# A hybrid encoder layer on eight cores: u and y loaded back in two loads each, decays on ScalarE, another order of the mixing work, three weight units loaded early

## The diff under test

u is stored in DRAM by frame step, channel and chunk, in pieces of 512 bytes, and its channels are put in another order on the host, so that each pair of blocks is loaded by one DMA with pieces of 4 KB. y is loaded by one DMA for each two blocks. The decays are made by ScalarE, two sets ahead, the first two during the first block's output product. Three own units go to other places and are loaded during that output product, after its steps 40, 43 and 46. MIX_ORDER is another. The host's permutation of weights and biases is left out below.

```diff
...
 AT = {u: n for n, u in enumerate(OWN_UNITS)}
-OWN_SLOTS = 12
+OWN_SLOTS, OWN_EARLY = 12, 3
 MIX_ORDER = [(what, int(i)) for what, i in (step.split() for step in """
-    pool 0, pool 1, pool 2, pool 3, gate 0, gate 1, gate 2, gate 3, states 0, ends 0, states 1, gate 4, ends 1, y 0, states 2, gelu 0,
-    gate 5, ends 2, y 1, states 3, gelu 1, gate 6, ends 3, y 2, gelu 2, gate 7, gate 8, y 3, gelu 3, gate 9, gate 10, gate 11,
-    gate 12, gate 13, gate 14, gate 15""".split(","))]
+    pool 0, pool 1, pool 2, pool 3, gate 0, states 0, gate 1, gate 2, ends 0, states 1, gate 3, gate 4, ends 1, y 0, states 2, gelu 0,
+    gate 5, gate 6, gate 7, ends 2, y 1, states 3, gelu 1, gate 8, gate 9, gate 10, ends 3, y 2, gelu 2, gate 11, gate 12, gate 13,
+    y 3, gelu 3, gate 14, gate 15""".split(","))]
...
         taps_dram = scratch("taps_dram", (4, P, 2 * P))
-        u_dram = scratch("u_dram", (4, P, T))
+        u_dram = scratch("u_dram", (4, L, P, K))
         y_dram = scratch("y_dram", (4, P, 8 * OWN))
...
         table = [view(big, 20480, T_END), view(ring, 4096, T_END), view(big, 12288, T_END), view(x_reg, 4096, T_END)]
-        dec, yv = view(tb_, 0, PJ, K), view(tb_, 512, 2, 8 * OWN)
+        dec, yv = view(tc_, 0, 2, PJ, K), view(tb_, 512, 2, 8 * OWN)
         hw, hfin = view(tb_, 784, 2, PJ, OWN + 1), view(tb_, 928, 2, NPAIR)
...
         own_w = [view(r, at, UNIT) for r, at in slot_at]
+        own_early = [view(gates_reg, 0, UNIT), view(gates_reg, UNIT, UNIT), view(ring, 8192, UNIT)]
         slot_free = [4] * 8 + [U_END] * 4
...
         y_stored = [sem(f"y_stored{j}") for j in range(4)]
...
         w_own_loaded = [sem(f"w_own_loaded{i}") for i in range(OWN_SLOTS)]
...
         def u_split(j, k):
             return w_at(N_STEP + 2 * STEPS + 2 * j + k // KT, k % KT)
+        def own_place(u):
+
+            if u < OWN_EARLY:
+                return own_early[u], w_own_loaded[OWN_SLOTS - OWN_EARLY + u], 16
+            turn, i = divmod(u - OWN_EARLY, OWN_SLOTS)
+            return own_w[i], w_own_loaded[i], 16 * (turn + 1 + (i >= OWN_SLOTS - OWN_EARLY))
+
...
             w = NZ if what == "pool" else N
-            pe.wait_ge(w_own_loaded[u % OWN_SLOTS], 16 * (u // OWN_SLOTS + 1))
+            place, loaded, count = own_place(u)
+            pe.wait_ge(loaded, count)
             if u == 3:
...
                 z = z_own[:, k, :] if what == "pool" else own_only(z_own[:, k, :])
-                mm = nc.tensor.matmul(out if what == "pool" else by_frame(out, OWN), own_w[u % OWN_SLOTS][:, k * P:(k + 1) * P], z,
+                mm = nc.tensor.matmul(out if what == "pool" else by_frame(out, OWN), place[:, k * P:(k + 1) * P], z,
                                       start=(k == 0), stop=(k == DT - 1))
...
                 act.wait_ge(m_out, n + 1)
-                act.dma_start(u_dram[n % 4, :, cols(n // 4)], u_half[n % 4]).then_inc(u_stored[n % 4], 16)
+                frames = slice(SB * (n // 4), SB * (n // 4) + SB)
+                act.dma_start(u_dram[n % 4, frames].rearrange("s p k -> p s k"), by_frame(u_half[n % 4], K)).then_inc(u_stored[n % 4], 16)
             elif n < 12:
...
             both = ((x_reg, 2048), (raw_reg, 0))[pair]
-            dst = view(*both, 16, K)
-            src = u_dram.rearrange("j (g c) t -> c (j g) t", c=GC)[:, 8 * first:8 * first + 16]
-            for s in range(L):
-                sp.dma_start(dst[GC * s:GC * s + GC], src[:, :, s * K:(s + 1) * K]).then_inc(ur_loaded[pair], 16)
+            src = u_dram.rearrange("j s (c g) k -> (s c) j (g k)", g=8)
+            sp.dma_start(view(*both, 2, 8 * K), src[:, first:first + 2]).then_inc(ur_loaded[pair], 16)
...
             pe.wait_ge(table_loaded[j], 16)
-            pe.wait_ge(ur_loaded[j // 2], 16 * L)
+            pe.wait_ge(ur_loaded[j // 2], 16)
             if j:
...
             st.sync()
-            st.do(tt(dec[:, :, :], m8_[:, now].unsqueeze(2).broadcast_to([P, PJ, K]),
-                     mask[:, :].unsqueeze(1).broadcast_to([P, PJ, K]), ALU.mult))
             dve.wait_ge(e_mm, j + 1)
...
             flat = lambda x: x.rearrange("p q k -> p (q k)")
-            st.do(nc.vector.tensor_tensor_scan(flat(r2), flat(dec), flat(r1), 0.0, ALU.mult, ALU.add))
-            st.do(nc.vector.tensor_tensor_scan(flat(r4), flat(dec), flat(r3), 0.0, ALU.mult, ALU.add))
+            dve.wait_ge(dec_made, PJ * (j + 1))
+            st.do(nc.vector.tensor_tensor_scan(flat(r2), flat(dec[:, j % 2]), flat(r1), 0.0, ALU.mult, ALU.add))
+            st.do(nc.vector.tensor_tensor_scan(flat(r4), flat(dec[:, j % 2]), flat(r3), 0.0, ALU.mult, ALU.add))
+
+        def act_dec(act, j):
+
+            if j < 2:
+                act.wait_ge(hid_made, hid_count(HT - 1, 1))
+            else:
+                act.wait_ge(hb_ready, j - 1)
+            for p in range(PJ):
+                nc.scalar.activation(dec[:, j % 2, p, :], mask[:, :], ACT.Copy, scale=m8_[:, PJ * j + p:PJ * j + p + 1]).then_inc(dec_made, 1)
...
             sp.wait_ge(pe_block, U_END)
-            src = y_dram.rearrange("j (t c) (g k) -> g c (j t) k", c=GC, k=OWN)
-            for g in range(8):
-                dst = y_own[GC * g:GC * g + GC].rearrange("p j (t k) -> p (j t) k", t=L)
-                sp.dma_start(dst[:, L * j0:L * j1], src[g, :, L * j0:L * j1]).then_inc(y_loaded, 16)
-
+            src = y_dram.rearrange("j (t c) (g k) -> (c g) (j t) k", c=GC, k=OWN)
+            dst = y_own.rearrange("p j (t k) -> p (j t) k", t=L)
+            sp.dma_start(dst[:, L * j0:L * j1], src[:, L * j0:L * j1]).then_inc(y_loaded, 16)
...
         def wait_unit(pe, u):
-            pe.wait_ge(w_own_loaded[u % OWN_SLOTS], 16 * (u // OWN_SLOTS + 1))
-            return own_w[u % OWN_SLOTS]
+            place, loaded, count = own_place(u)
+            pe.wait_ge(loaded, count)
+            return place
         POOL_BANK = lambda m: C[m // 3][:, (m % 3) * N:(m % 3 + 1) * N]
...
                 pe.wait_ge(m_scaled, 28)
-                pe.wait_ge(y_loaded, 16 * 16)
+                pe.wait_ge(y_loaded, 16 * 2)
             if m >= 2:
...
         def sp_own(sp, first, end):
             for u in range(first, end):
-                if u < OWN_SLOTS:
-                    sp.wait_ge(pe_block, slot_free[u])
+                place, loaded, _ = own_place(u)
+                i = u - OWN_EARLY
+                if u < OWN_EARLY:
+                    for n in ("T1", "T3", "T2", "T4"):
+                        sp.wait_ge(hid_stored[n], 16 * PAIRS)
+                elif i < OWN_SLOTS - OWN_EARLY:
+                    sp.wait_ge(pe_block, slot_free[i])
+                elif i < OWN_SLOTS:
+                    sp.wait_ge(pe_block, U_END + i - (OWN_SLOTS - OWN_EARLY) + 1)
                 else:
                     sp.wait_ge(pe_block, U_END + u - OWN_SLOTS + 1)
-                sp.dma_start(own_w[u % OWN_SLOTS], a["w_own"][u]).then_inc(w_own_loaded[u % OWN_SLOTS], 16)
+                sp.dma_start(place, a["w_own"][u]).then_inc(loaded, 16)
         PREP = (("sp", sp_[:, :]), ("b", braw_[:, :]), ("c", cc.rearrange("p c j g -> p (c j g)")), ("valid", valid[:, :]))
...
                         store_hidden(sp, PAIRS - 1, n)
+                if t in (40, 43, 46):
+                    sp_own(sp, (t - 40) // 3, (t - 40) // 3 + 1)
                 for b, first in ((0, 24), (1, 45)):
...
                         sp.dma_start(xres[b][:, t - first, :], a["x"][b, :, t - first, :]).then_inc(x_back[b], 16)
-            sp_own(sp, 0, 6)
+            sp_own(sp, 3, 6)
             sp_table(sp, 0)
-            sp_own(sp, 6, 8)
+            sp_own(sp, 6, 11)
             sp_ur(sp, 0)
             sp_table(sp, 1)
-            sp_own(sp, 8, 9)
+            sp_own(sp, 11, 12)
             sp_ur(sp, 1)
             sp_table(sp, 2)
-            sp_own(sp, 9, 12)
+            sp_own(sp, 12, 15)
             sp_table(sp, 3)
-            sp_own(sp, 12, 19)
+            sp_own(sp, 15, 22)
             sp_load_y(sp, 0, 2)
-            sp_own(sp, 19, 24)
+            sp_own(sp, 22, 28)
             sp_load_y(sp, 2, 4)
-            sp_own(sp, 24, len(OWN_UNITS))
+            sp_own(sp, 28, len(OWN_UNITS))
             sp.wait_ge(hb_ready, 4)
...
             sp.wait_ge(pooled, 4)
...
             for n, (first, end) in enumerate(PIECES[1]):
...
                 sp.dma_start(y_out[:, first:end, :], h_own[:, first:end, :]).then_inc(y_stored_out, 16)
...
             sp.wait_ge(y_stored_out, 16 * len(PIECES[1]))
...
                     prime_root(act, 2)
+                if t in (24, 26):
+                    act_dec(act, t // 2 - 12)
                 if t in (46, 47):
...
                     act_store_y(act, i)
+                elif kind == "ends" and i < 2:
+                    act_dec(act, i + 2)
             for m in range(DT):
...
```

(36 more changed lines are left out.)

## The computation

```python
proj = z @ p["w_in"] + p["b_in"]
u_ssm = proj[..., :D_SSM]                      # 512 channels, 32 groups of 16
u_pool = proj[..., D_SSM:D_SSM + D_POOL]
g_ssm, g_pool = split(sigmoid(proj[..., D_SSM + D_POOL:]))
# state-space branch: s_t = A s_(t-1) + B u_t per group, 64 complex states, by a scan over time
y = Re(C s) + d_skip * u ;  y = gelu(y) ;  a, g = split(y @ w_glu + b_glu) ;  y_ssm = a * sigmoid(g)
merged = g_ssm * y_ssm + g_pool * y_pool
h = h + rms_norm(merged @ p["w_out"], p["mix_post_g"])
```

## Baseline

| | before |
|---|---|
| time, median of 3 runs | 993.58 us (993.41 to 994.7) |
| the profiled execution's own time | 995.58 us |
| its span on the slowest core (core 1) | 993.8 us |
| spans of the other cores | 984.1 to 989.0 us |
| TensorE busy | 955.1 us, 96% |
| VectorE busy | 626.1 us, 63% |
| ScalarE busy | 359.8 us, 36% |
| DMA packets | 82773, of them 13456 under 512 B |

### One profiled run, no edit

One profiled execution on the slowest core, in us unless ns is written; L12 is line 12 of the kernel. 1 busy time (PEld: TensorE's weight loads), 2 busy tenths in 40 slices (PEclk: granted clock), 3 DMA queues, 4 the chain that ended last, 5 costly groups with the idle time before them and its releaser, 6 DMA issues.

```text
span 993.8 us, 14128 instructions; the slowest of 8 cores (984.1 to 993.8 us)
## 1 busy us (share of the span) xinstructions
PE 955.1 (96%) x5240; PEld 828.5 (83%) x5240; DVE 626.1 (63%) x1183; ACT 359.8 (36%) x664; POOL 63.0 (6%) x185
## 2 busy tenths in 40 slices
PE   7999999999999999999999999999996799899997
PEld 7787788888888888887788888887896799899997
DVE  1795878787787778774498666688826834222202
ACT  3662333333433433333355455585540012310101
POOL 0000008700000000000000000000026000000000
PEclk7899999999999999999999999999998789899999
DMA  8211432233353635547998575662289949788870
GB/s 257 89 38 64 125 138 96 85 138 117 111 141 136 152 121 159 150 128 181 303 283 234 158 221 148 171 186 68 87 275 230 322 137 320 262 260 285 285 254 23
DMA packets 82773, 172.54 MB, mean 174 GB/s; under 512 B 13456, under 2 KB 27280, under 8 KB 82192
## 3 DMA queue, kind: packets, MB, share of 16 engines
q1 hardware_dynamic: 80976, 169.25, 57.0%
q10 hardware_dynamic: 1728, 2.38, 0.7%
HBM read 141.61 MB, written 32.08 MB: 175 GB/s over the span
## 4 chain that ended last, share of the span: by engine, by line
PE 85%; DMA 6%; SPq 4%; DVE 3%; ACT 1%; issue 1%; DVEq 0%; ACTq 0%
PE bank L510 21%; PE bank L512 21%; PE bank L511 21%; PE bank L1735 8%; PE bank L1761 4%; DMA x_reg_sb<-tables_dram 2%; PE bank L1342 2%; SPq L1446 2%; PE bank L1676 2%; PE bank L1645 1%; DMA u_dram<-x_reg_sb 1%; DMA x_reg_sb<-x 1%; DMA raw_reg_sb<-w_out 1%; DMA raw_reg_sb<-hid_dram 1%; SPq L1282 1%
## 5 line engine op out<-in xcount | busy, mean ns | idle before, releaser
L510 PE MATMUL bank<-big_parts_sb,ring_parts_sb 128*128 128x512 f32 x692 | 272.2, 393 | 5.6 <-ACT bank L811 2.6
L512 PE MATMUL bank<-big_parts_sb,ring_parts_sb 128*128 128x512 f32 x692 | 270.8, 391 | 0.0
L511 PE MATMUL bank<-big_parts_sb,ring_parts_sb 128*128 128x512 f32 x692 | 270.6, 391 | 0.0
L404 DVE TENSOR_TENSOR ring_parts_sb<-raw_reg_sb,ring_parts_sb 128x512 fp32r<-128x512 f32 x255 | 173.0, 694 | 129.0 <-ACT ring_parts_sb L399 128.7
L399 ACT ACTIVATE ring_parts_sb<-raw_reg_sb 128x512 fp32r<-128x512 f32 x255 | 155.9, 627 | 134.8 <-PE bank L512 94.6
L510 PEld LDWEIGHTS bank<-big_parts_sb,ring_parts_sb 128*128 128x128 f32 x692 | 130.8, 189 | 34.5 <-issue 3.4
L512 PEld LDWEIGHTS bank<-big_parts_sb,ring_parts_sb 128*128 128x128 f32 x692 | 130.6, 189 | 27.3
L511 PEld LDWEIGHTS bank<-big_parts_sb,ring_parts_sb 128*128 128x128 f32 x692 | 130.8, 189 | 26.9
L510 PE MATMUL bank<-ring_parts_sb 128*128 128x512 f32 x308 | 120.3, 390 | 2.3 <-DVE ring_parts_sb L404 2.3
L511 PE MATMUL bank<-ring_parts_sb 128*128 128x512 f32 x308 | 119.9, 389 | 0.0
L512 PE MATMUL bank<-ring_parts_sb 128*128 128x512 f32 x308 | 119.8, 389 | 0.0
(11 more groups left out here) (267 smaller groups left out, 978.5 us busy)
## 6 DMA issues: line engine op xcount, KB each, us to landing
big_own_sb<-w_own SPq DMA_DIRECT2D x103, 512.0 KB, 5.4
raw_reg_sb<-w_gv SPq DMA_DIRECT2D x44, 512.0 KB, 4.4
raw_reg_sb<-hid_dram SPq DMA_DIRECT2D x77, 256.0 KB, 4.2
raw_reg_sb<-w_out SPq DMA_DIRECT2D x55, 256.0 KB, 3.5
tables_dram<-x_reg_sb SPq DMA_DIRECT2D x12, 512.0 KB, 7.0
hid_dram<-ta_sb SPq DMA_DIRECT2D x22, 256.0 KB, 5.2
hid_dram<-gates_reg_sb SPq DMA_DIRECT2D x22, 256.0 KB, 4.7
hid_dram<-ring_own_sb SPq DMA_DIRECT2D x22, 256.0 KB, 5.7
```

What stands on the lines that cost most here:

```text
L404: tt(w_lo[i], src, w_hi[i].bitcast(F32), ALU.subtract).then_inc(w_ready, 1)
L510: nc.tensor.matmul(out, ll, rh_, start=first, stop=False, skip_group_check=again)
L511: nc.tensor.matmul(out, lh, rh_, start=False, stop=False, skip_group_check=again)
L512: return nc.tensor.matmul(out, lh, rl, start=False, stop=last, skip_group_check=again)
```

## Forecast, written ahead of the run

DMA was taken to set the pace where mixing begins, with states products waiting for tables behind u's small pieces. About 11 us idle, 4 clock and 2 VectorE, minus 4 for y, made 13 us: 980.5 us, range 974 to 987.

## On the chip

The kernel needs nearly the same time, 0.27% less.

The changed kernel takes 991.71 us (median of 20 runs) beside 994.4 us for the kernel before (20 runs): the ratio is 0.9973, with a 95% interval of 0.9963 to 0.9984, so about 2.7 us are gained. The profiled execution took 989.29 us, with spans of 977.6 to 987.4 us over the cores. A few runs that lay far above the rest are left out of the ratio.

The account below looks back on a forecast made before the run.

Parts of the forecast that it names:

- Of 12.8 us of idle time about 11 come back: Mixing stage: of TensorE's idle time ahead of the four states products, 12.8 us, about 11 us would be regained.
- The later tables land 8 to 12 us earlier: Mixing stage: u's 2.1 MB need some 7 us instead of about 17, so later tables land 8 to 12 us earlier.
- While SyncE issues the loads of u, DMA is full at 118 GB/s: Start of mixing: during SyncE's 5.89 and 11.25 us of issuing u loads, DMA engines are full at 118 GB/s, then 356.
- has idle time ahead of it: Store of u before mixing: its 512-byte pieces were taken as having idle time ahead of the store; no size given.
- Some 4 us from the clock: States products: the later three run at half clock, 3.33 to 3.68 us against 1.97; about 4 us would come back.
- About 2 us from VectorE: VectorE's four mixing rounds: the decays leave it, 0.69 us in each, giving back about 2 us.
- Minus 4 us for the late y: End of mixing: y 3 has some 6 us of work behind it for a DRAM way of about 10, costing 4 us.

## Afterwards

### Why the prediction was wrong

The forecast was 980.5 us, 13 us less, with a range of 974 to 987; measured were 991.71 us, 2.7 us less. The direction was right. The main cause of the small gain: the waits of TensorE in the mixing stage were for the most part not removed but moved. Over the eight cores TensorE sat idle there for 10.8 us in the mean before, and for 7.9 us after the change. The waits ahead of the states products went from 7.6 to 4.7 us, those ahead of the y products from 3.1 to 0.3, and a new one came ahead of the gated output products, for y, from 0.1 to 2.9 us. Three kernels showed the exchange. With the old order alone put back the kernel took 990.9 us, no other time than the change, with 0 us of waiting for y and 3.5 us ahead of the y products. With the tables loaded in two parts the waits for the states fell by 2.5 us and the wait for y rose by 1.7. With the second load of u ahead of table 1, the wait for table 2 was gone and the one for table 1 was 5.5 us, and the time went back to 993.4 us.

A second cause is the spread over the cores. In the mean over all runs that the ratios count, the mean core gained 4.8 us (988.2 to 983.4) and the slowest only 2.5 (991.9 to 989.4). With the old order put back they took 985.1 and 988.8 us: what the new order gains on the mean core, it loses again on the slowest.

Point by point:

- *"Of 12.8 us of idle time about 11 come back."* This is the step that failed: 2.9 us of idle time came back in the mean over the cores. The 12.8 us are those of core 1, the slowest of one profile, ahead of its states products; the mean of all cores was 7.6, and the 2.7 us ahead of the second were on six of the eight cores a wait for VectorE and not for a table. Core 1 did gain 11.2 us (993.8 to 982.6), but core 0, which waited 8.3 us there before, went from 986.4 to 987.3 us, and the time is that of the slowest of eight. The prediction had the spans of the other cores, 984.1 to 989.0 us, and said that it took the 13 us only in part; its 980.5 is 993.6 less the whole of them. In these two profiles the mean span fell by 3.1 us: the stage lasted 5.5 us less, but began 1.7 us later, and what follows it took 0.7 us more.
- *The later tables land 8 to 12 us earlier.* They landed 2.6 and 2.3 us earlier in the mean (768.3 to 765.6 us, and 779.3 to 777.0), counted from the last store of u, which came later, table 2 5.3 us. The 2 MB of u do return in two loads without the stretches at some 118 GB/s, and SyncE has table 2 out 5.7 us earlier. But the issue was not what held the table: with the second load of u ahead of table 1, table 2 was issued by 750 us on every core and landed at 765.6 us as well, and with half a MB of table 1 and half a MB of its own put off, the part that the product needs came at 761.4 us. Nor were the loads of u as quick as forecast, 7 us for both: on core 1 the two took 7.0 and 6.6 us to landing, beside other transfers. The new way of u alone, in the kernel before, measured 993.8 us against 993.5: nothing, as TensorE then waited mostly for VectorE ahead of the states and y products (2.7 us ahead of the second states product, 4.5 ahead of the y products).
- *While SyncE issues the loads of u, DMA is full at 118 GB/s.* The second run of issues, 745.66 to 756.91 us, holds the stretch at 356 GB/s, in which table 1 came in. The small pieces moved before and after it (at 107 to 117 GB/s between 758 and 764 us). The sum of some 17 us of slow transfer stands all the same.
- *The store in 512-byte pieces "has idle time ahead of it".* Wrong: it shares the DMA engines with table 1, which SyncE now issues within 0.4 us of the first load. On core 1 it took 15.4 us to landing against 3.3 before, and on four of eight cores the second load of u had to wait 12.7 to 15.4 us for it. I had looked at its place before the change, when eight slow issues still stood between it and the table.
- *Some 4 us from the clock.* The time in the stage in which TensorE was not idle fell from 71.5 to 68.9 us, 2.6 us; the glu products behind the new wait gave 1.0 us of it back (15.0 to 16.0 us in the mean, 17 us on the cores with a wait of 6 us).
- *About 2 us from VectorE.* The decays cost what was said (1.6 us over the way from the first states product to the end of y 3, 47.9 against 46.3 us with the old order), but a kernel with the old order and the decays on VectorE gained as much as the change, 0.9967 of the time of before. In the new order, 5.5 us less work on VectorE brought some 2 us (0.9952 against 0.9973 of the time of before), not clear of the uncertainty.
- *Minus 4 us for the late y.* The mechanism was right and the size too small: 13.4 us pass on core 0 from the end of y 3 to the first glu product, of which 7.3 are filled. That left 6.1 us of waiting there, the same on cores 2 and 5, and 2.9 us in the mean. Moving y 3 two gates ahead took the mean wait down to 1.2 us and the time to 990.9 us, no clear gain: the slowest core of its profile still waited 3.7 us for y and 2.8 us ahead of the first states product.

What does carry the 2.7 us is narrowed, not shown part by part. The way of u alone brought nothing (993.8 us, 1.0005 of the time of before, 0.9991 to 1.0020). The three units loaded early and y in two loads, added to it in the old order and with the decays on VectorE, brought the whole gain (0.9967, 0.9954 to 0.9980). So neither the new order nor the decays on ScalarE is needed for it; which of the two additions counts was not tried. The new order in turn needs the new way of u: with the old one put back in the change, the cores at their usual clock took 987.4 us in the mean instead of 983.4, and TensorE waited 5.1 us ahead of the first states product where it waits 1.6.

### What to carry to other kernels

Sum a forecast over all cores, not on the slowest of one profile: what one core can win in a wait that the others don't have is not the gain of the kernel, and a change that makes the mean core faster can make the cores more unequal. When one engine issues a list of waits and transfers, making an issue cheaper lets the next large transfer start beside a small store that the list needs next; look at what will be issued at the same time. But an earlier issue is not an earlier landing: count the bytes that are still ahead of the transfer. And where several engines hand work round in a loop, moving work into a wait empties the place that it came from: name that place, and count the new wait there, before taking the old one as gain.

### What the runs showed of the hardware

- Beside a load in packets of 11.7 KB, a store in 512-byte packets got nearly as many packets through (159 against 162 in 6 us) and so 0.08 MB against 1.90. Nearly alone, the same kind of store moved 1.25 MB in 7 us. In the change, the cores on which the first load of u was issued within 0.1 us of the store had the long landing, the others not; it is not a clean rule, as in the kernel before with the new way of u one core of eight had 15.6 us at a distance of 0.4 us.
- Loads of u in 512-byte pieces ran at 118 GB/s with the DMA engines full, in a stretch followed by 356 GB/s. The Trainium skill, page "DMA: Bandwidth & Descriptors", section "Specifications", gives 512 bytes as the smallest transfer at line rate. For these loads the trace of the kernel before differs, with its 118 GB/s at 512 bytes, and decides here. The stores in pieces of the same size moved their 1.25 MB in 7 us at a DMA share of 65%, an estimate of some 270 GB/s for full engines, so the size of the pieces alone does not make the loads slow.
